# Attention: another block order in the last pair, meta copies moved, value products ahead of the projection

### What does this kernel compute?

```python
def block(args):
    i, qi = args
    q_pos = i * Q_BLOCK + jnp.arange(Q_BLOCK)
    valid = (key_pos[None, :] < q_pos[:, None]) & (key_pos[None, :] >= pad)
    zlog = jnp.einsum('bqhd,bkhd->bhqk', qi, kp) * scale
    log_beta = jax.nn.log_sigmoid(zlog)
    log_keep = jnp.where(valid, log_beta - zlog, 0.0)
    after = lax.cumsum(log_keep, axis=3, reverse=True) - log_keep
    w = jnp.where(valid, jnp.exp(log_beta + after), 0.0)
    return jnp.einsum('bhqk,bkhd->bqhd', w, vp)
```

### What was edited?

The last pair takes its blocks in the order 6, 7, 8, 3, 4, 5, 0, 1, 2 (the other pairs stay at 0 to 8). What hung on block 0 or block 1 of a pair hangs on its first or second step now. On TensorE a step was scores, transpose of V, projection, meta transpose, value products; it is scores, value products, half the projection, transpose of V, the other half, meta transpose. On ScalarE the store moves up behind the first high part, and the meta copy and meta split move ahead of the second high part. The scores that block 8 stashes go to other columns of PSUM. VectorE keeps its order.

```diff
@@ -1020,10 +1020,26 @@
 GROUPS = 3 * NT
 
 
+LAST_ORDER = (6, 7, 8, 3, 4, 5, 0, 1, 2)
+SENDS = 2 * NSTEP - 1
+
+
+def sent_order(blocks):
+
+    counts = [2 * (j > 0) + (i == 0) for i, j in enumerate(blocks)]
+    return [sum(counts[:i]) for i in range(NSTEP)]
+
+
+SENT_OF = sent_order(range(NSTEP)), sent_order(LAST_ORDER)
+V_SENT = [SENDS * p + (2 if p == PAIRS - 1 else 0) for p in range(PAIRS)]
+
+
 class Step:
 
     def __init__(self, n):
-        self.n, self.p, self.j = n, n // NSTEP, n % NSTEP
+        self.n, self.p, self.i = n, n // NSTEP, n % NSTEP
+        self.j = self.i if self.p < PAIRS - 1 else LAST_ORDER[self.i]
+        self.stash = self.j == 3 if self.p < PAIRS - 1 else self.i == 0
         self.rows = P if self.j else META
         self.keys = META + P * self.j
         self.wide = min(self.keys, SEQ)
@@ -1037,7 +1053,7 @@
 
     def sent(self, a):
 
-        return SENDS * self.p + 2 * self.j - 1 + a
+        return SENDS * self.p + SENT_OF[self.p == PAIRS - 1][self.i] + a
 
     def turn(self):
 
@@ -1055,7 +1071,6 @@
 NORMED_EARLY = 3
 NORMED_AT = {1: 3, 2: 4, 3: 5, 10: 6, 11: 7}
 PSCALE = 32768.0
-SENDS = 2 * NSTEP - 1
 SENT_SLOTS, SENT_SIGNALS = 3, 4
 
 
@@ -1106,7 +1121,7 @@
         flat = S.ps[:, :, :].rearrange("p a n -> p (a n)")
         lin_ps = lambda g: S.ps[:, g % 2, 0:TB]
         z_ps = lambda a: flat[:, (2 + 2 * a) * BANK:(4 + 2 * a) * BANK]
-        z_more = flat[:, 2 * BANK:6 * BANK].rearrange("p (a n) -> p a n", a=2)[:, :, BANK:BANK + META]
+        z_more = flat[:, 2 * BANK:6 * BANK].rearrange("p (a n) -> p a n", a=2)[:, :, 2 * BANK - META:2 * BANK]
         turn_ps = S.ps[:, 6, :]
         half = lambda a: slice(a * HD, (a + 1) * HD)
         o_ps = lambda n: S.ps[:, 7, 0:ATT[n].rows]
@@ -1147,7 +1162,7 @@
                     sp.dma_start_transpose(turned[t.slot][:, a, 0:2 * t.j, :], sent[:, e % SENT_SLOTS, 0:2 * P * t.j]).then_inc(landed(e)[0], 16)
 
                 def turn_values(p):
-                    e = SENDS * p
+                    e = V_SENT[p]
                     sp.wait_ge(s_left_lo, e + 1)
                     if p >= 2:
                         sp.wait_ge(s_pv, NSTEP * (p - 1))
@@ -1159,7 +1174,7 @@
                     if ATT[s].j:
                         for a in range(2):
                             turn_left(s, a)
-                    else:
+                    if ATT[s].i == 0:
                         turn_values(ATT[s].p)
                     if s % NT == 0 and s // NT + BY_POOL < QKV_B + EARLY:
                         load(s // NT + BY_POOL + SLOTS)
@@ -1224,7 +1239,7 @@
 
                 def scores(n):
                     t = ATT[n]
-                    if t.j == 0:
+                    if t.i == 0:
                         pe.wait_ge(s_low, 2 * NT * (t.p + 1))
                     pe.wait_ge(s_keep, 2 * n)
                     queries = [[x[half(a), t.q0:t.q0 + t.rows] for x in q16[t.p % 2]] for a in range(2)]
@@ -1234,7 +1249,7 @@
                             for a in range(2):
                                 last = nc.tensor.matmul(z_ps(a)[0:t.rows, lo_:hi_], queries[a][x], keys[a][y][:, lo_:hi_],
                                                         start=(i == 0), stop=(i == 2))
-                    if t.j == 3:
+                    if t.stash:
                         for i, (x, y) in enumerate(PASSES):
                             for a in range(2):
                                 last = nc.tensor.matmul(z_more[:, a, :], q16[t.p % 2][x][half(a), T - P:T], k16[t.p % 2][y][half(a), SEQ:T],
@@ -1257,8 +1272,10 @@
                     t = ATT[n]
                     if n:
                         pe.wait_ge(s_o, n)
-                    if t.j == 1:
-                        pe.wait_ge(*landed(SENDS * t.p))
+                    if t.i == 0:
+                        pe.wait_ge(s_vlo, t.p + 1)
+                    if t.i <= 1 and t.j:
+                        pe.wait_ge(*landed(V_SENT[t.p]))
                     if t.j:
                         for a in range(2):
                             pe.wait_ge(*landed(t.sent(a)))
@@ -1268,8 +1285,6 @@
                                     nc.tensor.matmul(o_ps(n)[half(a)], vt[:, t.p % 2, (NSTEP - 1) * (x + 1) - t.j + m, half(a)],
                                                      turned[t.slot][:, a, y * t.j + m, :], start=(m == 0 and i == 0), stop=False,
                                                      skip_group_check=True)
-                    else:
-                        pe.wait_ge(s_vlo, t.p + 1)
                     pe.wait_ge(s_wlo, n + 1)
                     nc.tensor.matmul(o_ps(n), vm16[:, t.p % 2, :], wm16[:, n % 2, 0:t.rows], start=(t.j == 0), stop=True,
                                      skip_group_check=True).then_inc(s_pv, 1)
@@ -1285,14 +1300,16 @@
                 for s in range(STEPS + LAG):
                     if s < STEPS:
                         scores(s)
-                    if s < STEPS and ATT[s].j == 1:
+                    if s >= LAG:
+                        values(s - LAG)
+                    if s + GROUPS < (QKV_B + EARLY) * NT:
+                        linear(s + GROUPS, 0, DB // 2)
+                    if s < STEPS and ATT[s].i == 1:
                         turn_v(ATT[s].p)
                     if s + GROUPS < (QKV_B + EARLY) * NT:
-                        linear(s + GROUPS, 0, DB)
+                        linear(s + GROUPS, DB // 2, DB)
                     if 1 <= s <= STEPS:
                         turn_w(s - 1)
-                    if s >= LAG:
-                        values(s - LAG)
 
             @block.scalar
             def _(act):
@@ -1323,7 +1340,7 @@
                             act.wait_ge(s_turn, ATT[n - 3].turn() + 1)
                             if ATT[n - 3].j:
                                 act.wait_ge(s_left_lo, ATT[n - 3].sent(1) + 1)
-                    if a == 1 and t.j == 3:
+                    if a == 1 and t.stash:
                         nc.scalar.activation(left_more[:, 0:META], z_more[:, 0, :], ACT.Sigmoid, scale=-0.125)
                         nc.scalar.activation(left_more[:, 2 * META - 1:META - 1:-1], z_more[:, 1, :], ACT.Sigmoid, scale=-0.125).then_inc(s_stashed, 1)
                     if a == 0 and t.keys > t.wide:
@@ -1417,27 +1434,26 @@
                     if s < STEPS:
                         for a in range(2):
                             odds(s, a)
-                        if ATT[s].j == 1:
-                            copy_v(ATT[s].p)
                         if ATT[s].j:
                             left_high(s, 0)
+                    if s >= LAG:
+                        store(s - LAG)
+                    if s < STEPS and ATT[s].i == 1:
+                        copy_v(ATT[s].p)
                     if s % NT == 0 and s // NT + BY_POOL < QKV_B + EARLY:
                         weight_high(s // NT + BY_POOL)
                     if s + GROUPS < (QKV_B + EARLY) * NT:
                         place(s + GROUPS)
                     if s - 1 in NORMED_AT:
                         chunk_high(NORMED_AT[s - 1])
-                    if s < STEPS:
-                        if ATT[s].j:
-                            left_high(s, 1)
-                        else:
-                            values_high(ATT[s].p)
                     if 1 <= s <= STEPS:
                         copy_w(s - 1)
                         split_high(s - 1)
-                    if s >= LAG:
-                        store(s - LAG)
-                    if s < STEPS and ATT[s].p and ATT[s].j == 4:
+                    if s < STEPS and ATT[s].j:
+                        left_high(s, 1)
+                    if s < STEPS and ATT[s].i == 0:
+                        values_high(ATT[s].p)
+                    if s < STEPS and ATT[s].p and ATT[s].i == 4:
                         square(ATT[s].p - 1)
 
             @block.vector
@@ -1539,28 +1555,28 @@
                     if s >= STEPS:
                         split_weights(s - LAG)
                         continue
-                    if ATT[s].j == LAG:
+                    if ATT[s].i == LAG:
                         split_values(ATT[s].p)
                     if s >= LAG:
                         split_weights(s - LAG)
                     scan(s, 0)
                     scan(s, 1)
-                    if ATT[s].j == 0:
+                    if ATT[s].j:
+                        left_low(s, 0)
+                    if ATT[s].i == 0:
                         v_steps(ATT[s].p)
-                    else:
-                        left_low(s, 0)
                     if s + GROUPS in SPLIT:
                         low(s + GROUPS)
                     if ATT[s].j:
                         left_low(s, 1)
-                    else:
+                    if ATT[s].i == 0:
                         values_low(ATT[s].p)
                     if s in NORMED_AT:
                         norm_chunk(NORMED_AT[s])
                     if s % NT == 0 and s // NT + BY_POOL < QKV_B + EARLY:
```

(2 more changed lines are left out.)

### Where does the old version spend its time?

One profiled execution on the slowest core, in us unless ns is written; L12 is line 12 of the kernel. 1 busy time (PEld: TensorE's weight loads), 2 busy tenths in 40 slices (PEclk: granted clock), 3 DMA queues, 4 the chain that ended last, 5 costly groups with the idle time before them and its releaser, 6 DMA issues. The chain is left out here.

```text
span 2331.9 us, 44629 instructions
## 1 busy us (share of the span) xinstructions
PE 2202.1 (94%) x18332; PEld 1411.5 (61%) x18332; DVE 1592.7 (68%) x2016; ACT 1036.3 (44%) x1883; POOL 607.0 (26%) x379
## 2 busy tenths in 40 slices
PE   7999998899999889989999999999999999999997
PEld 4666665555555556656666665458644445588846
DVE  7876887888888855787777774257688484236544
ACT  3226765667666643434444443235543232124221
POOL 3555762000000120064333331000256442001060
PEclk9999999999999989999999999999999999989998
DMA  3113213676766631211111113326333612032412
GB/s 130 48 52 101 82 55 71 116 130 125 135 126 126 110 107 63 94 41 50 55 55 59 55 51 118 101 74 212 124 102 104 212 55 82 23 101 72 158 60 73
DMA packets 279377, 216.24 MB, mean 93 GB/s; under 512 B 194752, under 2 KB 245120, under 8 KB 277776
## 3 DMA queue, kind: packets, MB, share of 16 engines
q1 hardware_dynamic: 279184, 213.51, 34.0%
HBM read 145.77 MB, written 25.76 MB: 74 GB/s over the span
## 5 line engine op out<-in xcount | busy, mean ns | idle before, releaser
L1519 DVE TENSOR_TENSOR_SCAN att_left<-att_left,att_unseen_prefix 16x16 f32<-16x16 f32 (+5 forms) x144 | 177.9, 1276 | 28.2 <-ACT att_left L1332 26.9
L2912 PE MATMUL ps<-second_x_hi,whi_z 128*128 128x512 f16 (+1 forms) x480 | 179.1, 373 | 2.6 <-DVE second_x_lo L1740 1.4
L1219 PE MATMUL ps<-x_hi,whi_z 128*128 128x348 f16 x560 | 176.7, 315 | 4.7 <-DVE att_q L1450 4.7
L2913 PE MATMUL ps<-second_x_lo,whi_z 128*128 128x512 f16 (+1 forms) x480 | 178.8, 372 | 0.0
L2914 PE MATMUL ps<-second_x_hi,wlo_z 128*128 128x512 f16 (+1 forms) x480 | 178.8, 372 | 0.0
L1221 PE MATMUL ps<-x_hi,wlo_z 128*128 128x348 f16 x560 | 175.3, 313 | 0.0
L1220 PE MATMUL ps<-x_lo,whi_z 128*128 128x348 f16 x560 | 175.3, 313 | 0.0
L1352 ACT ACTIVATE att_left_split<-att_left 128x256 f16<-128x256 f32 (+7 forms) x128 | 87.2, 681 | 111.9 <-DVE att_left L1519 111.1
L2215 PE MATMUL ps<-x_lo,whi_z 128*128 128x342 f16 x432 | 133.2, 308 | 0.0
L2214 PE MATMUL ps<-x_hi,whi_z 128*128 128x342 f16 x432 | 132.8, 308 | 0.0
L2216 PE MATMUL ps<-x_hi,wlo_z 128*128 128x342 f16 x432 | 132.6, 307 | 0.0
(11 more groups left out here) (657 smaller groups left out, 6438.7 us busy)
## 6 DMA issues: line engine op xcount, KB each, us to landing
wraw_z<-in_w_second SPq DMA_DIRECT2D x30, 512.0 KB, 3.6
wraw_z<-in_w_up SPq DMA_DIRECT2D x26, 512.0 KB, 3.5
wraw_z<-in_w_qkv SPq DMA_DIRECT2D x24, 512.0 KB, 4.2
wraw_z<-in_w_down SPq DMA_DIRECT2D x20, 512.0 KB, 4.3
raw_down<-in_w_down SPq DMA_DIRECT2D x20, 512.0 KB, 4.1
seg<-dt_a_sums SPq DMA_DIRECT2D x18, 512.0 KB, 5.1
wraw_z<-in_w_up SPq DMA_DIRECT2D x36, 256.0 KB, 3.7
second_work<-parked_units SPq DMA_DIRECT2D x7, 1280.0 KB, 6.0
```

What stands on the lines that cost most here:

```text
L1219: nc.tensor.matmul(lin_ps(g), hi, xhi, start=(kb == 0), stop=False)
L1519: nc.vector.tensor_tensor_scan(x, x, unseen, 1.0, ALU.mult, ALU.max).then_inc(s_scan, 1)
L2912: nc.tensor.matmul(out, hi, xhi, start=(j == 0), stop=False)
L2913: nc.tensor.matmul(out, hi, xlo, start=False, stop=False)
```

### What were the times without the change?

| what | value |
|---|---|
| median of 3 runs | 2334.75 us (2331.86 to 2334.78) |
| profiled execution: time, span | 2333.68 us, 2331.9 us |
| PE, DVE, ACT, POOL busy, share of the span | 94%, 68%, 44%, 26% |
| granted TensorE clock, mean | 0.982 |
| waits of PE between 430 and 828 us for ACT, DVE (meta weights) and the turned weights | 44.6 us |
| of these behind the last projection group, at the end (7.48, 0.58 and 3.06) | 11.1 us |
| one projection group in a step (805.46 to 809.17) | 3.7 us |
| scores against 912 keys | 1.47 us |
| 30 and 36 value products | 1.03 and 1.20 us |
| transpose of a block's meta columns | 0.27 us |
| cut of a weight block on DVE, every third step | 1.22 us |

### What did the forecast say?

The prediction took TensorE to bound the attention: 2335 us before, plus 130 us of new waits for the meta weights' low part, less 45 us of removed waits, gives 2420 us; range 2375 to 2450 us in 8 of 10 cases.

### Did it help?

Run time went up by 6.8%.

The changed kernel takes 2490.83 us in the median (2488.84 to 2493.73), the kernel before 2334.7 us: ratio 1.0676, 95% interval 1.0661 to 1.0691, so 156 us slower. The direction was forecast; the time lies 41 us above the upper end of the range.

The account below looks back on a forecast made before the run.

Parts of the forecast that it names:

- What bounds the stage, and what the change takes away: Attention: TensorE is the busy engine and bounds the stage; the change removes its small listed waits, about 45 us.
- The last pair's order: End of attention: the last blocks are short, so TensorE's drain shrinks; counted within the about 45 us taken away.
- The chain behind the new wait: From the projection's end through ScalarE and VectorE to the low part of the meta weights: 2.9 us, middle block.
- The size of the new wait: TensorE before the meta product: 0.9 us in a middle block, 1.8 us mean, 130 us over 72 steps.
- The clock: TensorE's products in attention: the forecast's sum had no term for a change of clock.
- The way to the other side: ScalarE and VectorE overlap more, new waits under 0.1 us a step, about 2295 us; chance of faster 0.12.
- The moved meta copies: ScalarE: placement, meta copy and meta split ahead of the second high part, which therefore comes later in the 2.9 us chain.

### Why the prediction had the side right and the size wrong

The main cause: the value products of a block, put directly behind a step's scores, need the low part of the meta weights, which VectorE had ready only 2.25 us later in the mean. TensorE waited 157.3 us for it in 70 of 72 steps, where the kernel before had 8.6 us. The kernel before takes 2331 to 2335 us, the changed one 2490.8 us. With the value products moved half a projection later, and nothing else, it took 2364.7 us. With the value products behind the whole projection and the store back with them, the rest as changed, it took 2344.8 us. With that low part made one step sooner on VectorE, and nothing else touched, it took 2386.9 us.

- **What bounds the stage, and what the change takes away.** Forecast: TensorE bounds the attention, and the moves take away about 45 us of small waits. The amount came true: idle time there was 53.4 us, and after the change what isn't a wait of the meta product is 6.5 us (163.8 less 157.3). The reason did not, so the amount is partly luck. With the value products and the store put back and the other moves kept, the idle time was 57.2 us: those moves together save nothing. The small waits are hidden behind the new one, because TensorE comes later to each of them. The store's early place alone wasn't run. The last pair's order alone saved 5 us of idle time (48.4 against 53.4).
- **The chain behind the new wait.** Forecast: placement, meta copy, meta split, second high part, second low part and the split on VectorE, 2.9 us, all of it behind the projection's end. Right: in such a step it ran from 643.19 to 646.08 us, 2.9 us.
- **The size of the new wait: a term that was too small.** Forecast: 0.9 us in a middle block, 1.8 us as a mean of all steps, 130 us in all. Measured: 1.32 us in that block, 2.18 us as a mean of all 72 steps, 157.3 us. In the middle block the chain was right and TensorE's side wasn't: transpose, scores and products took 1.8 us from the first start to the last end, not 2.0, since they overlap at their edges, and the chain began 0.2 us behind the transpose. The mean of nine steps was an estimate without a table. In a pair from the middle of the attention the waits are 1.08 to 3.22 us, 2.07 us in the mean; the long ones have a weight cut (1.22 us), a sum of squares (1.22 us) or the longest low parts in the chain. In the first two pairs they add up to 26.1 and 23.5 us instead of 18.7 us. There ScalarE and VectorE also prepare chunks of a later projection's input in the chain (1.06 and 1.29 us each), which the forecast didn't name: about 12 of the 27 us that were missing.
- **The clock: the step that failed, a term put at nothing.** The sum took every product at the duration of the kernel before. The same matmuls of the attention took 467.2 us where they had taken 419.6, 47.6 us more, because the granted clock in the stage fell from 0.97 to 0.90 on average, in stretches of half speed. With all terms at their measured size: 2335 + 157 - 47 + 48 = 2493 us, against 2490.8 measured. Of the distance between 2420 and that, 27 us are the wait and 48 us are the clock. With the wait at its measured size and no term for the clock the sum would be about 2447 us, still inside the range of 2375 to 2450 us; the clock took the time out of it.
- **The way to the other side.** The case in which ScalarE and VectorE overlap enough to have the low parts ready didn't come about. VectorE couldn't overlap here: it reaches the split only behind a low part for which it waits itself, 0.88 us in the step looked at.
- **The moved meta copies.** Forecast as part of the chain, and right: with copy and split put back behind the second high part the kernel took 2423.0 us, 68 us less (34 us of idle time and 34 us of busy time). They had been moved nearer to the product that needs them, but on the wrong engine: the chain goes on through VectorE, which has to wait for the second high part before it gets to the split. With the value products late and the copies still early there was no such cost of tens of microseconds: the whole was 13.6 us above the kernel before.
- **The last pair's order.** Forecast as part of the 45 us, at most the 11.1 us of the drain. Alone it gave 2330.2 us beside 2332.9 us, a ratio of 0.9989 (0.9979 to 0.9999). The drain's idle time fell from 11.1 to 3.4 us, but part of that was lost ahead of it: the last pair starts with a long block, whose transpose of V waited 5.0 us where it was 1.7 us, and its longest wait for the meta split was 2.8 us where it was 1.5 us.

In the ring of waits the rule for reading is the one that the Trainium skill states in "Perfetto Trace Analysis", section Optimization Strategy: find the gaps of the contended engine, find the semaphore and the instruction that ends each, and see how that dependency can start sooner. The trace agrees: the instruction it named was the cause, and starting it sooner took 104 us off. The same section says that a gap which repeats can mean too few buffers; here 70 repeated gaps came from the order of instructions, with as many buffers as before.

What stays open: why the kernel with value products and store at the end and the rest as changed is still 13.6 us above the kernel before. Its trace has 3.8 us more idle time (57.2 against 53.4) and 4.2 us more busy time in the attention, 8 us in all. With a name are the waits for V's meta rows (16.2 us against 12.1 for V's transpose before), those for the meta split (17.6 against 8.6) and a single one of 4.9 us in the last pair; against them, the waits for the meta copy at the meta transposes fell from 14.1 to 0.6 us. How much V's transpose and V's meta copy cost, and how much the early meta copies, wasn't run one by one; of the remaining moves only the last pair's order was run alone.

### What carries over to other kernels?

Before an instruction moves ahead of a long independent piece of work, ask of every input what the piece was hiding: list the instructions between the last common event (here the projection's end) and the input, on all engines and in program order, and compare their sum with what is left on the moved side. If the work that starts the chain is itself behind the moved instruction, the chain becomes a ring, and its length is the step. A move aimed at the waits seen in the profile can cost more than all of them, and the next input, the one that never showed, stands right behind the first: here DMA at 33.8 us once the split came early.

### What did the runs show of the hardware?

The busy time of TensorE grew with its waits, but not in proportion to them. Attention as one stretch, idle time as its length less TensorE's busy time, 4405 to 4415 matmuls seen in each. The last column counts stretches of the projections in the timeline in which products follow each other at 0.29 us instead of 0.15 us:

| kernel | idle us | busy us | granted clock | slow stretches |
|---|---|---|---|---|
| order of the last pair alone | 48.4 | 417.6 | 0.98 | 3 |
| before | 53.4 | 419.6 | 0.97 | 3 |
| value products and store at the end, rest as changed | 57.2 | 423.8 | 0.97 | 5 |
| value products in mid-projection | 77.6 | 426.5 | 0.97 | 8 |
| split one step sooner | 98.2 | 426.8 | 0.96 | 12 |
| copies back | 129.5 | 433.5 | 0.94 | 14 |
| changed | 163.8 | 467.2 | 0.90 | 33 |

From 53 to 98 us of idle time the busy time grows by 7 us, and from 130 to 164 us of idle time by 34 us. In the changed kernel the engine fell to half speed (granted clock 0.50, the level of 1.2 GHz) at 730.3 us and again at 740.5 us, each time in the middle of a projection, and was back at 2.4 GHz some 3.3 us later. The waits ahead of it, from 700 us on, were 2.13, 1.43, 2.51, 1.32 and 2.37 us, one in each step, then 2.28 us before the second fall. In that pair the clock fell in the projections behind the waits of 2.37, 2.28, 2.39 and 3.22 us and not behind the one of 2.51 us, so the last wait alone doesn't decide it; what does stays open. The Trainium skill tells in "TensorE: Matmul & The Clock Gate", section HAM oscillation, of a kernel whose clock drops again and again to half because TensorE waits between bursts of products; its waits are for DMA, these are for VectorE, and this trace agrees with the alternation of the two levels.
